# Hybrid decoder step on eight cores: memory keys and values by three split passes, and the recurrence without its mask

## The chip, the cores and the metric

The kernel runs as one program on the 8 cores of one Trainium2 chip. The metric is device time in microseconds (us) of the slowest core. Engines are named as in the profile: PE is TensorE, DVE is VectorE, ACT is ScalarE, POOL is GpSimd, SP is SyncE.

## The reference, cut to what matters

One step of a hybrid decoder layer: three token mixers (a gated linear recurrence, gated linear attention, a state-space scan), then cross attention over 256 memory tokens, then a gated feed-forward layer. The change touches the recurrence and the projections of the memory:

```python
def rg_lru_branch(x_in, gate_in, h0, conv_buf, conv_w, conv_b, wa, ba, wx, bx, lam):
...
    a = jnp.exp(log_a)
    u = jnp.sqrt(-jnp.expm1(2.0 * log_a)) * (i * xc).astype(jnp.float32)
    a_cum, h_from_zero = lax.associative_scan(_lru_combine, (a, u), axis=1)
    h = a_cum * h0.astype(jnp.float32)[:, None] + h_from_zero
...
def memory_kv(mem, g, wk, wv):
    b_, m_, _ = mem.shape
    mn = rmsnorm(mem, g)
    return ((mn @ wk).reshape(b_, m_, XA_HEADS, XA_HD), (mn @ wv).reshape(b_, m_, XA_HEADS, XA_HD))
```

All of it is float32. The memory is 256 x 1024, `wk` and `wv` are 1024 x 1024. Sequence length is 1024 (128 tokens are owned by each core, 896 come before them as context), width 1024, and the group of short samples adds 8 tokens per core.

## The kernel before, in words

Every engine runs an instruction stream that was written by hand; semaphores join them. `plan()` (L93) lists, in TensorE's order, the jobs (each takes one of 8 PSUM banks in turn) and the weight units (512 KB each, 128 x 8 x 128 floats), which SP loads into a ring of 6 slots: a unit is loaded once the unit six before it has been used (`used`, `w_half`).

The stretch around the change is the head of the program, some 250 us long. For t = 0 to 7 TensorE computes `lx{t}`, one eighth of the recurrence's input for all 1032 tokens, in three groups of 344 columns. It does so in three passes of split values: weights and input are each kept as a high part (`Wh`, `Hh`, type float32r) and a low part (`Wl`, `Hl`), and high*high + high*low + low*high are summed (`whole`, L629). In each period t from 1 to 7 the order on TensorE is `lx{t}`, the small gate matmuls of the recurrence for t-1 (`head_gates`, L719), one job of the memory (`FILL[t][0]`: keys `mk0` to `mk3`, values `mv0` to `mv2`) and one job for the owned tokens (`FILL[t][1]`). The memory jobs are plain float32 matmuls (`owned`, L643, for keys, with 256 columns; `memory`, L669, for values). Each float32 matmul stands in the trace as two instructions.

The other engines follow one period behind. ScalarE takes `lx{t}` out of PSUM (`conv_in`), makes the high part of the next `lx` weights (`make_hi`), computes the gates (`lru_gates`) and stores finished keys and values to DRAM (`put_memory`). VectorE makes low parts (`make_lo`: `Wl` is written over the raw unit), convolves (`conv`), and runs the recurrence as a scan along the free axis (`lru_scan`, L1771). In period 0 it also normalizes the memory (eight instructions at L1646 on the tile `GA`). GpSimd sits inside each recurrence: after VectorE's last product it clears the columns between prompt and sample, puts in the sample's start state and multiplies the 896 context columns of `U` by a mask `PMR` (L571 to L574), and VectorE's scan waits for it. The mask zeroes the inputs of those context tokens that a core does not have. GpSimd also stores the normalized memory to DRAM (`m_scr`, L578) and loads it back late (L605) for the last memory job `mv3`, which runs inside cross attention (L1131).

After period 7 come `r2`, `k0`, `gao`, `ga6`, `r3`, `ga5`, `k1`, `ga4`, `ga3`, and then the key tiles `kt0_0`, `kt0_1` and so on (`keys`, L766), which are again three split passes, of 256 columns, with PSUM banks shared with the `ga` jobs that VectorE reads in `log_gates` (L1820).

Of the kernel before, what the change touches and what calls it, by code (L numbers as in the profile page):

```python
# [21 lines left out]
F32 = mybir.dt.float32  # L22
# [6 lines left out]
NCORES = 8  # L29
P = 128  # L30
# [58 lines left out]
FILL = [[], ["mk0", "lg1"], ["mk1", "lg2"], ["mk2", "lg3"], ["mk3", "q0"], ["mv0", "q1"], ["mv1", "r0"], ["mv2", "r1"]]  # L89
# [4 lines left out]
def plan():  # L94
# [23 lines left out]
    for t in range(DT):  # L118
# [109 lines left out]
def turned(t):  # L228
# [16 lines left out]
RING_AT = {name: n for n, name in enumerate(RING)}  # L245
assert all(UAT[f"k{c}.0"] % SLOTS < SLOTS - 1 for c in range(2)) and RING_AT["k0.0"] % HI_SLOTS == 0
# [5 lines left out]
    "pq": (P, CT, NQ), "gn": (P, 2), "tm": (P, 2, SH), "pmt": (P, PT + 2), "pmr": (P, PRE),  # L252
# [6 lines left out]
def build_program():  # L259
# [4 lines left out]
    with ctx:  # L264
        def sb(name, shape):
# [112 lines left out]
        SQ0 = lb[5][:, 0:T]  # L378
        MRS = BF[:].rearrange("p i n -> p (i n)")[:, 0:M]
# [25 lines left out]
        m_scr = nc.dram_tensor("m_scr", [P, DT, M], F32, kind="Internal").ap()  # L405
# [143 lines left out]
        def _(pool):  # L549
# [54 lines left out]
            pool.wait_ge(S("mem_out"), 16)  # L604
            pool.dma_start(MEM3, m_scr).then_inc(S("kv_back"), 16)  # L605

        @block.tensor
        def _(pe):
# [48 lines left out]
            def memory(name):  # L657
                if name[:2] == "mk":
# [1647 lines left out]
```

## Time and profile before

| | |
|---|---|
| Median of 3 runs | 833.61 us (832.74 to 833.64) |
| Profiled execution, own time | 834.49 us |
| Its span on the slowest core (core 3) | 833.0 us; the cores 828.3 to 833.0 us |
| Mean granted TensorE clock, core 3 | 0.995 of full speed |
| TensorE busy, core 3 | 806.9 us of the span |

The profile page gives one execution as seen by the hardware profiler on the slowest core. Busy times are for that core; the time after a bar is idle time and what ended it. In a timeline a row is a start, a duration, an engine, a line and an operation, and the bracket behind it is the idle time before it with its releaser. Matmuls overlap, so a matmul's price is the distance between two starts and not its duration.

### The profile page before, as it was taken

Reading aid. Unit: us, or ns where it says so; the run is one execution under the profiler, and the core shown is the slowest. Engines: PE = TensorE matmul, PEld = TensorE weight load, DVE = VectorE, ACT = ScalarE, POOL = GpSimd, SP = SyncE. Lnnn points to the kernel's source line nnn. Section 1 sums busy time; section 2 is a strip of 40 time slices with the busy share of each in tenths; the row PEclk is TensorE's granted clock in tenths of the full one; section 3 lists DMA queues with packets and bytes.
Section 4 is the critical chain, followed back from the end, with each engine's and each line's share of the span. In section 5 each row is a group of like instructions: output and inputs, shape, how many; then the busy total and the mean of one; then the engine's idle time right before and its main releaser. Section 6 shows DMA issues by size and latency. Waiting matters only on the chain.

```text
span 833.0 us, 16101 instructions; the slowest of 8 cores (828.3 to 833.0 us)
## 1 busy us (share of the span) xinstructions
PE 806.9 (97%) x5806; PEld 753.2 (90%) x5806; DVE 385.6 (46%) x649; ACT 297.6 (36%) x540; POOL 29.9 (4%) x60
## 2 busy tenths in 40 slices
PE   3999999999989999999999999999999999999996
PEld 3899999999868988899899999999689989999996
DVE  3885576665464164201357666787352121222111
ACT  6746876866984142112323122222030121100100
POOL 1001101111110000000000000000100000000000
PEclk9999999999989999999999999999999999999999
DMA  8824543234401335224432324334978837888884
GB/s 232 264 76 153 153 139 106 90 112 139 164 27 63 106 124 149 92 102 155 150 114 78 127 77 127 103 114 136 304 247 264 267 102 252 267 278 291 285 272 145
DMA packets 39520, 134.16 MB, mean 161 GB/s; under 512 B 6177, under 2 KB 7201, under 8 KB 38802
## 3 DMA queue, kind: packets, MB, share of 16 engines
q1 hardware_dynamic: 35378, 119.20, 45.1%
q0 software_dynamic: 1520, 8.42, 3.1%
q10 hardware_dynamic: 2544, 5.51, 2.1%
q8 instruction: 48, 0.79, 0.4%
q14 instruction: 30, 0.25, 0.1%
HBM read 127.77 MB, written 5.34 MB: 160 GB/s over the span
## 4 chain that ended last, share of the span: by engine, by line
PE 92%; DMA 3%; ACT 2%; issue 2%; DVE 1%; POOL 0%; DVEq 0%; SPq 0%; ACTq 0%; POOLq 0%
PE PS L643 34%; PE PS L629 22%; PE PS L1172 5%; PE PS L766 5%; PE PS L807 5%; PE PS L688 3%; PE PS L669 3%; DMA W<-wch 2%; PE PS L620 2%; PE PS L719 2%; PE PS L828 2%; PE PS L1131 1%; DMA hX<-xP 1%; PE PS L895 1%; PE PS L775 1%
## 5 line engine op out<-in xcount | busy, mean ns | idle before, releaser
L629 PE MATMUL PS<-Hh,Wh 128*128 128x344 f32 x392 | 126.9, 324 | 0.0
L643 PEld LDWEIGHTS PS<-hO,W 128*128 128x128 f32 x1024 | 121.6, 190 | 4.6 <-issue 3.7
L629 PE MATMUL PS<-Hh,Wl 128*128 128x344 f32 x392 | 125.2, 319 | 0.0
L629 PE MATMUL PS<-Hl,Wh 128*128 128x344 f32 x392 | 125.2, 319 | 0.0
L643 PE MATMUL PS<-hO,W 128*128 128x136 f32 x1024 | 124.4, 280 | 0.0
L643 PE MATMUL PS<-L,W 128*128 128x136 f32 x832 | 97.7, 279 | 0.3 <-DVEq L2134 0.3
L643 PEld LDWEIGHTS PS<-L,W 128*128 128x128 f32 x832 | 96.9, 190 | 0.7 <-issue 0.7
L629 PEld LDWEIGHTS PS<-Hh,Wh 128*128 128x128 f32 x392 | 73.6, 188 | 0.7 <-issue 0.7
L629 PEld LDWEIGHTS PS<-Hl,Wh 128*128 128x128 f32 x392 | 73.7, 188 | 0.0
L629 PEld LDWEIGHTS PS<-Hh,Wl 128*128 128x128 f32 x392 | 73.7, 188 | 0.0
L1188 ACT ACTIVATE L<-PS 128x336 f32<-128x336 f32 (+3 forms) x96 | 31.9, 367 | 57.4 <-PE PS L777 24.4
L1188 ACT ACTIVATE L<-L 128x1035 f32<-128x1035 f32 (+2 forms) x20 | 19.2, 958 | 85.3 <-DVEq L2033 84.8
L1188 ACT ACT_TABLE_LOAD x28 | 35.9, 1283 | 22.2 <-DVEq L1756 7.3
L1172 PE MATMUL PS<-GA,W 128*128 128x136 f32 x352 | 41.9, 279 | 0.0
L1172 PEld LDWEIGHTS PS<-GA,W 128*128 128x128 f32 x352 | 41.3, 190 | 0.0
L1646 DVE SCALAR_TENSOR_TENSOR L<-L,PQ 128x1035 f32<-128x1035 f32 (+1 forms) x30 | 36.1, 1204 | 3.2
L1188 ACT ACTIVATE HTA<-HA 128x272 f32<-128x272 f32 (+1 forms) x16 | 6.0, 375 | 85.0 <-DVEq L2132 85.0
L643 PE MATMUL PS<-YB,W 128*128 128x136 f32 x288 | 34.7, 280 | 0.1
L643 PEld LDWEIGHTS PS<-YB,W 128*128 128x128 f32 x288 | 33.8, 190 | 1.0 <-issue 1.0
L1646 DVE SCALAR_TENSOR_TENSOR HA<-PS,HA 128x272 f32<-128x272 f32 (+1 forms) x16 | 5.9, 371 | 60.0 <-PE PS L1172 35.1
L766 PE MATMUL PS<-Wl,Hh 128*128 128x256 f32 x112 | 32.4, 289 | 0.0
L1646 DVE SCALAR_TENSOR_TENSOR L<-L,PV 128x1035 f32<-128x1035 f32 x24 | 31.1, 1297 | 2.6
(345 smaller groups left out, 1313.1 us busy)
## 6 DMA issues: line engine op xcount, KB each, us to landing
W<-wch SPq DMA_DIRECT2D x211, 512.0 KB, 5.0
hX<-xP SPq DMA_DIRECT2D x8, 516.0 KB, 11.5
XR<-xT ACTq DMA_DIRECT2D x5, 448.0 KB, 4.3
L<-xT ACTq DMA_DIRECT2D x3, 448.0 KB, 3.5
GA<-memT SPq DMA_DIRECT2D x2, 512.0 KB, 18.6
m_scr<-GA POOLq DMA_DIRECT2D x1, 1024.0 KB, 5.8
L<-vs POOLq DMA_DIRECT2D x1, 1024.0 KB, 14.5
HA<-kts POOLq DMA_DIRECT2D x1, 1024.0 KB, 18.2
```

Source lines behind the costliest of these rows:

```text
L620: return pe.transpose(out, in_, ident[0:n, 0:n])
L629: mm = pe.matmul(bank(f"{name}:{g}")[0:m, 0:n], A[:, k], X[:, k, c0:c0 + n], start=k + p == 0, stop=k == DT - 1 and p == 2)
L643: mm = pe.matmul(bank(job)[:, i * n:(i + 1) * n], raw(u)[:, k], X[:, k], start=k == 0, stop=k == DT - 1)
L669: mm = pe.matmul(out, MEM[:, k, m * P:(m + 1) * P], W[:, slots, k], start=k == 0, stop=k == DT - 1)
L688: mm = pe.matmul(bank(f"{name}:{g}")[0:m, 0:n], A[:, k], X[:, k, c0:c0 + n], start=k + p == 0, stop=k == DT - 1 and p == 2)
L719: done(pe.matmul(bank(name)[:, 0:GRP], WAX[r, t], lb[2 + t % 2][r, g * GRP:(g + 1) * GRP], start=True, stop=True), name)
L766: mm = pe.matmul(out, X[:, k, c * P:(c + 1) * P], B[:, 0:2, k], start=k + p == 0, stop=k == DT - 1 and p == 2)
L807: mm = pe.matmul(bank(f"gt{d}"), A, X, start=c == PT - 1 and p == 0, stop=c == 0 and p == 2)
L828: mm = pe.matmul(out, GTm[:, k, h * DK:(h + 1) * DK], W[:, slots, k], start=k == 0, stop=k == DT - 1)
L1172: mm = pe.matmul(bank(f"fd{t}")[:, 0:NO], raw(n)[:, j], F[:, k], start=k == 0, stop=k == FT - 1)
L1188: return act.activation(out, in_, func, **kw)
L1646: return dve.scalar_tensor_tensor(out=out, in0=in0, scalar=scalar, in1=in1, op0=op0, op1=op1)
```

## The change

1. The seven memory jobs of the head become three passes of split values (48 float32r matmuls of 256 columns in place of 16 float32 ones). The high parts of their weights (`MWh`) are cast by GpSimd (`memory_hi`), the low parts are subtracted on VectorE over the raw unit (`memory_lo`). The memory itself is split too: ScalarE makes the high part `MEMh` in two instructions, VectorE the low part `MEMl` in two. High and low parts lie in areas of the tile that are free at that time (`GA`, `KEA`, `MG`); the gate weights `WAX` move from `GA` to `XR`.
2. In period 1 `lg1` runs ahead of `mk0` (it was behind it), and `mk3` moves from period 4 to period 6, the values `mv0`, `mv1` one period up. On VectorE the normalization of the memory goes ahead of the first convolution (it was behind it).
3. The mask of the recurrence goes. Where GpSimd multiplied 896 columns of `U`, it multiplies 8 elements of `A` (the first of each block of 128), by a vector of 8, and clears one element of `A`, as soon as the squares of `A` are there (`a2`) and no longer after VectorE's product. The sample's start state is copied by VectorE. The block of `pmr` shrinks from 896 to 8 columns.
4. The memory is no longer stored and loaded back: `mv3` gets the raw memory from the input (L605 reads `memT`), VectorE multiplies it by the norm's weights in two instructions ahead of the first residual, and ScalarE applies the row scale `RSM` when it takes `mv3` out of PSUM (two instructions in place of one). For `RSM` the job `nm` gets two small matmuls more.
5. In the last recurrence `r_gate(2)` goes ahead of the wait for `a2`, and on ScalarE `r_tanh(3)` and the copy of `k0` go ahead of the last square root.

```diff
-FILL = [[], ["mk0", "lg1"], ["mk1", "lg2"], ["mk2", "lg3"], ["mk3", "q0"], ["mv0", "q1"], ["mv1", "r0"], ["mv2", "r1"]]
+FILL = [[], ["mk0", "lg1"], ["mk1", "lg2"], ["mk2", "lg3"], ["mv0", "q0"], ["mv1", "q1"], ["mk3", "r0"], ["mv2", "r1"]]
...
-        for name in FILL[t]:
+        for name in FILL[t] if t > 1 else reversed(FILL[t]):
             fill(name)
...
+            def memory_hi(t, i):
+                if t >= DT:
+                    return
+                u = UAT[f"{FILL[t][0]}.{i}"]
+                loaded(pool, u)
+                if t > 1 and i == 0:
+                    ready(pool, FILL[t - 1][0])
+                pool.tensor_copy(MWh[:, i], raw(u)).then_inc(S("mw_hi"), 1)
+                pool.wait_ge(S("mw_hi"), 2 * t - 1 + i)
+            pool.wait_ge(S("consts"), 1)
+            memory_hi(1, 0)
+            memory_hi(1, 1)
             pool.wait_ge(S("small_in"), 16 * 6)
             for t in range(DT):
-                pool.wait_ge(S("u_raw"), t + 1)
-                U, A = LRU_U[t % 2], LRU_A[t % 2]
-                link(pool.memset(U[:, LP:XS0], 0.0))
-                pool.tensor_copy(U[:, XS0 - 1:XS0], PV[:, t, V_H0:V_H0 + 1])
-                pool.memset(A[:, LP:XS0], 0.0)
-                link(pool.tensor_tensor(U[:, 0:PRE], U[:, 0:PRE], PMR, MUL))
-                pool.sem_inc(S("u"), 1)
...
+                memory_hi(t + 2, 0)
+                pool.wait_ge(S("a2"), t + 1)
+                A = LRU_A[t % 2]
+                starts = A[:, 0:LP:P]
+                link(pool.tensor_tensor(starts, starts, PMR, MUL))
+                link(pool.memset(A[:, XS0 - 1:XS0], 0.0))
+                pool.sem_inc(S("a_set"), 1)
+                memory_hi(t + 2, 1)
...
-            def memory(name):
-                if name[:2] == "mk":
-                    return owned(name, MEM, M)
+            def memory(t):
+
+                name = FILL[t][0]
                 u = UAT[f"{name}.0"]
-                loaded(pe, u)
-                loaded(pe, u + 1)
+                pe.wait_ge(S("mw_lo"), 2 * t)
                 begin(name)
                 for m in range(2):
...
+                    for k in range(DT):
+                        Xh, Xl = MEMh[k // 4][:, k % 4], MEMl[:, k]
+                        ms = slice(m * P, (m + 1) * P)
+                        if name[:2] == "mk":
+                            out, Al = bank(name)[:, m * M:(m + 1) * M], Wl[:, (u + m) % SLOTS, k]
+                            passes = ((MWh[:, m, k], Xh), (MWh[:, m, k], Xl), (Al, Xh))
+                        else:
+                            s = u % SLOTS
+                            out = bank(name)[:, m * CH:(m + 1) * CH].rearrange("p (s f) -> p s f", f=P)
+                            passes = ((Xh[:, ms], MWh[:, :, k]), (Xl[:, ms], MWh[:, :, k]), (Xh[:, ms], Wl[:, s:s + 2, k]))
+                        for p, (A, X) in enumerate(passes):
+                            mm = pe.matmul(out, A, X, start=k + p == 0, stop=k == DT - 1 and p == 2)
...
-            total("nm", [MSQ[0][:, 0]], M)
+            begin("nm")
+            pe.matmul(bank("nm")[:, 0:M], ones[:], MSQ[0][:, 0], start=True, stop=True)
+            for m in range(2):
+                mm = pe.matmul(bank("nm")[:, M + m * SH:M + (m + 1) * SH], MSQ[0][:, 0, m * P:(m + 1) * P], ones[:, 0:SH],
+                               start=True, stop=True)
+            done(mm, "nm")
...
+            def memory_lo(t, i):
+                if t >= DT:
+                    return
+                u = UAT[f"{FILL[t][0]}.{i}"]
+                dve.wait_ge(S("mw_hi"), 2 * t - 1 + i)
+                tt(Wl[:, u % SLOTS], raw(u), MWh[:, i].bitcast(F32), SUB).then_inc(S("mw_lo"), 1)
+
             def lru_scan(t):
...
+                if t == DT - 1:
+                    r_gate(2)
+                memory_lo(t + 2, 0)
                 dve.wait_ge(S("a2"), t + 1)
...
-                    r_gate(2)
+                memory_lo(t + 2, 1)
                 dve.wait_ge(S("umul"), t + 1)
                 link(tt(U[:, 0:XCW], U[:, 0:XCW], T1[:, 0:XCW], MUL))
-                dve.sem_inc(S("u_raw"), 1)
+                link(dve.tensor_copy(U[:, XS0 - 1:XS0], PV[:, t, V_H0:V_H0 + 1]))
                 if t == DT - 2:
                     r_gate(1)
-                dve.wait_ge(S("u"), t + 1)
+                dve.wait_ge(S("a_set"), t + 1)
...
+                if t == 0:
+                    for i in range(2):
+                        dve.wait_ge(S("mem_rs"), 2 + i)
+                        ks = slice(4 * i, 4 * i + 4)
+                        ins = tt(MEMl[:, ks], MEM[:, ks], MEMh[i][:].bitcast(F32), SUB)
+                    ins.then_inc(S("mem_n"), 1)
+                    memory_lo(1, 0)
+                    memory_lo(1, 1)
...
+            dve.wait_ge(S("kv_back"), 48)
+            for i in range(2):
+                ks = slice(4 * i, 4 * i + 4)
+                ins = tt(MEM3[:, ks], MEM3[:, ks], PV[:, ks, V_NMEM:V_NMEM + 1].broadcast_to([P, 4, M]), MUL)
+            ins.then_inc(S("mem_n"), 1)
             dve.wait_ge(S("xo_back"), 16)
```

The order on VectorE between the first convolution and the low part of `lx2` (the instruction `Wl<-W,Wh`; `GA` holds the memory, `HTA` the low-rank gate input, `GB` the GeLU's polynomial), before:

```order
L1730 COPY LCT<-L 128x3 [waits dve_chain]
L1731 COPY LCT<-L 128x3
L1646 SCALAR_TENSOR_TENSOR GA<-GA,PV,BF 128x256 [waits dve_chain,mem_rs]
L1646 SCALAR_TENSOR_TENSOR GA<-GA,PV,BF 128x256 x7
L1649 TENSOR_TENSOR HTA<-HTA,SG 48x1024 [waits ps_free3,ps_free4,ps_free5]
...
L1738 TENSOR_SCALAR GB<-GB 128x272 [waits dve_chain,g_sq]
L1649 TENSOR_TENSOR GB<-GB,YB 128x272 [waits dve_chain]
L1649 TENSOR_TENSOR Wl<-W,Wh 128x1024 [waits dve_chain,w_hi]
L1646 SCALAR_TENSOR_TENSOR YB<-GB,YB 128x272 [waits g_th]
```

And now:

```order
L1691 SCALAR_TENSOR_TENSOR GA<-GA,PV,BF 128x256 [waits dve_chain,ps_free0,ps_free1,ps_free2,mem_rs]
L1691 SCALAR_TENSOR_TENSOR GA<-GA,PV,BF 128x256 x7
...
L1775 COPY LCT<-L 128x3 [waits dve_chain]
L1776 COPY LCT<-L 128x3
L1694 TENSOR_TENSOR MEMl<-GA,MEMh_66 128x1024 [waits dve_chain,mem_rs]
L1694 TENSOR_TENSOR MEMl<-GA,MEMh_67 128x1024 [waits mem_rs]
L1694 TENSOR_TENSOR Wl<-W,MWh 128x1024 [waits mw_hi] x2
L1694 TENSOR_TENSOR HTA<-HTA,SG 48x1024 [waits ps_free3,ps_free4,ps_free5]
...
L1783 TENSOR_SCALAR GB<-GB 128x272 [waits dve_chain,g_sq]
L1694 TENSOR_TENSOR GB<-GB,YB 128x272 [waits dve_chain]
L1694 TENSOR_TENSOR Wl<-W,Wh 128x1024 [waits dve_chain,w_hi]
L1691 SCALAR_TENSOR_TENSOR YB<-GB,YB 128x272 [waits g_th]
```

On VectorE four subtractions of 1024 columns (two for `MEMl`, two for the weights of `mk0`) now stand between the memory's normalization and the low part of `lx2`, and the normalization stands ahead of the convolution that ends with the copies to `LCT`.

The order on GpSimd in the first recurrence (t = 0), which the scan of VectorE waits for (`KEA` holds the mask), before:

```order
L565 MEMSET HTA 32x1032 [waits pool_chain]
L571 MEMSET L 128x3 [waits small_in,u_raw]
L572 COPY L<-PV 128x1 [waits pool_chain]
L573 MEMSET L 128x3
L574 TENSOR_TENSOR L<-L,KEA 128x896
L578 DMA m_scr<-GA 128x2048 [waits pool_chain,mem_n]
```

And now:

```order
L569 MEMSET HTA 32x1032 [waits pool_chain]
L578 CAST MWh<-W 128x1024 [waits consts,w_in0]
L578 CAST MWh<-W 128x1024 [waits mw_hi,w_in1]
L578 CAST MWh<-W 128x1024 [waits mw_hi,small_in,w_in3,ps_ready6]
L589 TENSOR_TENSOR L<-L,KEA 128x8 [waits mw_hi,a2]
L590 MEMSET L 128x1 [waits pool_chain]
L578 CAST MWh<-W 128x1024 [waits pool_chain,w_in4]
```

GpSimd no longer waits for VectorE's product (`u_raw`) but for ScalarE's squares (`a2`); the product with the mask has 8 columns in place of 896, the store of the memory is gone, and casts of weight units, each behind a landed load (`w_in`) or a finished memory job (`ps_ready`), stand ahead of it and behind it.

## Rows read from the trace of the kernel before

**Rows 1.** The page's first part: busy time, share of the span, instructions of each engine.
```profile
PE 806.9 (97%) x5806; PEld 753.2 (90%) x5806; DVE 385.6 (46%) x649; ACT 297.6 (36%) x540; POOL 29.9 (4%) x60
```

**Rows 2.** Waits of TensorE, core 3: total, times, longest (us); the two in question.
```profile
PE PS L766 <- DVEq L1820: 2.8, 1, 2.8
PE PS L750 <- DVE RZ L1646: 1.1, 1, 1.1
```

**Rows 3.** Timeline of TensorE: start us, us, what; the jobs around lx2, mk1, mv1.
```profile
53.29 3.87 PE L643 MATMUL PS<-hO,W 128*128 128x136 f32 x32
...
70.48 0.41 PE L629 MATMUL PS<-Hh,Wh 128*128 128x344 f32 x1
...
83.92 7.17 PE L643 MATMUL PS<-GA,W 128*128 128x256 f32 x32
90.93 3.87 PE L643 MATMUL PS<-hO,W 128*128 128x136 f32 x32
...
180.22 7.41 PE L669 MATMUL PS<-W,GA 128*128 128x128 f32 x64
187.46 3.87 PE L643 MATMUL PS<-hO,W 128*128 128x136 f32 x32
```

**Rows 4.** TensorE's split job kt0_0, first, second and last of 24 matmuls; its weight loads.
```profile
238.82 0.39 PE L766 MATMUL PS<-Wh,Hh 128*128 128x256 f32 x1
239.04 0.28 PE L766 MATMUL PS<-Wh,Hl 128*128 128x256 f32 x1
...
241.66 0.28 PE L766 MATMUL PS<-Wl,Hh 128*128 128x256 f32 x1
...
L766 PEld LDWEIGHTS PS<-Wl,Hh 128*128 128x128 f32 x112 | 22.2, 198 | 0.0
```

**Rows 5.** Timeline of TensorE: the small sums of squares ahead of nm.
```profile
39.96 1.63 PE L697 MATMUL PS<-ones,L 128*128 128x16 f32 x14
```

**Rows 6.** Timeline of VectorE from the first convolution to the low part of lx2.
```profile
45.99 0.17 DVE L1649 TENSOR_TENSOR L<-L,RSX 128x8 f32<-128x8 f32 x1 [0.40 <-DVE PQ L1698]
...
53.13 3.26 DVE L1646 SCALAR_TENSOR_TENSOR GA<-GA,PV,BF 128x256 f32<-128x256 f32 x8 [0.36 <-DVE LCT L1731]
56.30 1.21 DVE L1649 TENSOR_TENSOR HTA<-HTA,SG 48x1024 f32<-48x1024 f32 x1
...
67.51 1.23 DVE L1649 TENSOR_TENSOR Wl<-W,Wh 128x1024 fp32r<-128x1024 f32 x1 [2.01 <-ACT Wh L1188]
```

**Rows 7.** GpSimd's groups of instructions, and the landing of weight loads (40 to 70 us).
```profile
L574 POOL TENSOR_TENSOR XR<-XR,KEA 128x896 f32<-128x896 f32 x4 | 8.5, 2122 | 0.0
...
L584 POOL COPY L<-SG 128x1024 f32<-128x1024 f32 x1 | 1.0, 1033 | 111.6 <-PE PS L807 111.6
...
DMA to landing us min/median/max: 3.5/3.8/4.7
```

**Rows 8.** Windows: us, busy time, PEclk, DMA: core 3 (246 to 251), core 0 (237 to 242).
```profile
246.00:251.00 5.00, 5.00 (x24) 4.96 (x24) 3.71 (x6) 2.47 (x5) 0.00 (x0) 0.51 0.00 0
...
237.00:242.00 5.00, 5.00 (x26) 4.43 (x24) 2.12 (x1) 4.73 (x8) 2.86 (x4) 0.66 0.08 19
```

**Rows 9.** Timelines of VectorE (end of the recurrence) and TensorE (kt0_1).
```profile
234.08 2.36 DVE L1649 TENSOR_TENSOR Wl<-W,Wh 128x1024 fp32r<-128x1024 f32 x2 [0.24 <-DVE XR L1646]
...
241.24 2.31 DVE L1771 TENSOR_TENSOR_SCAN L<-XR 128x1035 f32<-128x1035 f32 x1 [3.30 <-POOLq L575]
...
244.77 0.69 DVE L1646 SCALAR_TENSOR_TENSOR GA<-PS,KEA 128x512 f32<-128x512 f32 x1
...
245.82 0.55 PE L766 MATMUL PS<-Wh,Hh 128*128 128x256 f32 x1 [2.83 <-DVEq L1820]
```

**Rows 10.** Third load of the memory (GpSimd issue, landing) and VectorE's first residual.
```profile
594.74 0.56 POOL L605 DMA_DIRECT2D XR<-m_scr  x1 [9.10 <-PE PS L895]
...
XR<-m_scr POOLq DMA_DIRECT2D x1, 1024.0 KB, 22.0
...
637.16 0.44 DVE L1646 SCALAR_TENSOR_TENSOR HA<-PS,HA 128x272 f32<-128x272 f32 x1 [3.18 <-PE PS L643]
```

More of the change, by code:

```diff
@@ L245 @@
 RING_AT = {name: n for n, name in enumerate(RING)}
+assert all(UAT[f"mv{c}.0"] % SLOTS < SLOTS - 1 for c in range(3))
 assert all(UAT[f"k{c}.0"] % SLOTS < SLOTS - 1 for c in range(2)) and RING_AT["k0.0"] % HI_SLOTS == 0
@@ L656, in _ @@
             pe.wait_ge(S("consts"), 1)
-            def memory(name):
-                if name[:2] == "mk":
-                    return owned(name, MEM, M)
+            def memory(t):
+                name = FILL[t][0]
                 u = UAT[f"{name}.0"]
-                loaded(pe, u)
-                loaded(pe, u + 1)
+                pe.wait_ge(S("mw_lo"), 2 * t)
                 begin(name)
                 for m in range(2):
-                    for c0, slots in runs(u, 2):
-                        n = P * (slots.stop - slots.start)
-                        out = bank(name)[:, m * CH + c0 * P:m * CH + c0 * P + n].rearrange("p (s f) -> p s f", f=P)
-                        for k in range(DT):
-                            mm = pe.matmul(out, MEM[:, k, m * P:(m + 1) * P], W[:, slots, k], start=k == 0, stop=k == DT - 1)
+                    for k in range(DT):
[10 more added lines that the diff above has]
+                            mm = pe.matmul(out, A, X, start=k + p == 0, stop=k == DT - 1 and p == 2)
+                    if m == 0 and u in HALF_AT:
+                        mm.then_inc(S("w_half"), 1)
                 done(mm, name)
@@ L728, in _ @@
                 if t == 1:
-                    pe.wait_ge(S("mem_n"), 1)
-                memory(FILL[t][0])
+                    owned(FILL[t][1], hO)
+                    pe.wait_ge(S("mem_n"), 2)
+                memory(t)
                 if t == 1:
                     turn_dt()
-                owned(FILL[t][1], hO)
+                else:
+                    owned(FILL[t][1], hO)
             head_gates(DT - 1)
@@ L1123, in last_values @@
                 if m == 0:
+                    pe.wait_ge(S("mem_n"), 3)
                     begin("mv3")
@@ L1278, in _ @@
             act_to(RST[:], RST[:], ACT.Exp, scale=-1.0).then_inc(S("rs_t"), 1)
-            rsqrt(MRS, "nm", M, D)
+            ready(act, "nm")
+            rows = bank("nm")[:, M:M + 2 * SH].rearrange("p (c h) -> p c h", h=SH)[:, :, 0]
+            act_to(RSM, rows, ACT.Ln, bias=EPSC[:], scale=1.0 / D)
+            link(act_to(MRS, bank("nm")[:, 0:M], ACT.Ln, bias=EPSC[:], scale=1.0 / D))
+            act.sem_inc(ps_free[JOB["nm"][0]], 1)
+            act_to(RSM, RSM, ACT.Exp, scale=-0.5)
+            link(act_to(MRS, MRS, ACT.Exp, scale=-0.5))
             act.sem_inc(S("mem_rs"), 1)
@@ L1621, in _ @@
             ready(act, "mv3")
-            link(act_to(VM[:, :, 3 * XD:4 * XD], pair("mv3", M), ACT.Copy))
+            for m in range(2):
+                link(act_to(VM[:, m, 3 * XD:4 * XD], pair("mv3", M)[:, m], ACT.Copy, scale=RSM[:, m:m + 1]))
             act.sem_inc(ps_free[JOB["mv3"][0]], 1)
@@ L1786, in _ @@
                             ready(dve, f"l{x}{t - 2}:{g}")
-                conv(t, [PV[:, t, V_CW + j:V_CW + j + 1] for j in range(CW)], PV[:, t, V_CB:V_CB + 1], 0, LCT[:, t], "lct")
-                dve.sem_inc(S("conv"), 1)
                 if t == 0:
@@ L1793, in _ @@
                     ins.then_inc(S("mem_n"), 1)
+                conv(t, [PV[:, t, V_CW + j:V_CW + j + 1] for j in range(CW)], PV[:, t, V_CB:V_CB + 1], 0, LCT[:, t], "lct")
+                dve.sem_inc(S("conv"), 1)
+                if t == 0:
[6 more added lines that the diff above has]
+                    memory_lo(1, 1)
                     for g in range(3):
```

61 lines of the change are left out of this document (34 added, 27 removed).

## The prediction

> **What bounds the kernel now.** I read the page's first part first: TensorE is busy 97% of the span [rows 1], so a change pays through TensorE's own instructions or through the few places where it waits. The list of TensorE's waits shows two of them in the stretch that the change touches, 1.1 and 2.8 us, both on VectorE, at the end of the head [rows 2]. All else that the change takes from GpSimd, VectorE or ScalarE is worth something only there, or costs something where a new wait for them appears. So I next read TensorE's timeline by jobs, for the price of a memory job now; then the split jobs that are already in the kernel, for its price after; then VectorE's timeline at both ends of the head.
>
> **Memory jobs.** In the timeline `mk1` runs from 83.92 to the start of `lg2` at 90.93, 7.01 us; five more of the seven are of this kind, and `mv1`, whose weights wrap around the ring, takes 7.24 (180.22 to 187.46) [rows 3]: 6 x 7.01 + 7.24 = 49.30 us. The three-pass form with 256 columns is there already: in `kt0_0` the first start is 0.22 us ahead of the second, and the other 22 follow at (241.66 - 239.04) / 22 = 0.119 us [rows 4]. A new job has 48 of them: 0.22 + 47 x 0.119 = 5.81 us, seven take 40.67. The gain is **8.63 us**, all of it on the path while TensorE waits for nothing. A rule of the Trainium skill would make it larger: "FP8 and Floating Point Precision", TensorE Precision Notes, has true float32 as four passes, so that three would cost three quarters, 5.26 us a job as an estimate, and the sum below would be 3.9 us lower. The row of `kt0_0` speaks against it, since 5.81 us is what 48 such matmuls take here; I go by the row.
>
> **`nm`** gets two matmuls of 16 columns, four instructions in the trace's count; 14 like them take 1.63 us [rows 5], so **+0.47 us**, ahead of `lx1`.
>
> **A new wait at `lx2`.** On VectorE the normalization (53.13 to 56.30) and the convolution (45.99 to 53.13) change places, which leaves the instruction behind them at 56.30 [rows 6]. In between now stand four subtractions of 1024 columns, 2.36 us a pair [rows 9]: 4.72 us. VectorE now was idle for 2.01 us ahead of the low part of `lx2` at 67.51, so it was through with what comes before at 65.50 [rows 6]; now that is 70.22, and the low part ends at 71.45. TensorE now starts `lx2` at 70.48 [rows 3]; with `nm` and the shorter `mk0` it would be ready at 70.48 + 0.47 - 1.20 = 69.75. It waits **1.70 us**. Other waits here have cover: the convolution ends 3.17 us later, still about 1 us ahead of the gate matmuls that read it (they start at about 57.1, which is `lg0` at 53.29 plus its job [rows 3], and 0.47 later in the change); the weights of `mk0` are subtracted by 61, and TensorE, now with `lg1` first, wants them at about 63. The second weight unit of `mk0` is loaded once `lx1` is through, at 53.29 + 0.47, lands 3.8 us later, at 57.6, and is cast by GpSimd. No trace of before shows that cast. Its bounds are a plain copy of the same size, 1.03 us, and a two-input instruction, 2.12 x 1024 / 896 = 2.42 us [rows 7]; I take 1.03, as it has one input. With either it is done by 60.0, and VectorE comes to it at 59.8, so its price is 0 to 0.2.
>
> **The clock after that wait.** Behind the wait of 2.8 us core 3's TensorE has a granted clock of 0.51, its lower level (1.2 GHz), for 5.00 us, in which 24 matmuls of `kt0_1` start [rows 8]; at 0.119 they would take 2.86, so the price was 2.1 us. On core 0 the window 237 to 242, behind a wait of the same place as core 3's 1.1 us, shows 0.66: 5.00 x 0.34 = 1.7 us lost. A wait of 1.70 us behind the tiny transposes of `dtt` lies between; its price is 0 to 2.1. I take **+1.7**, core 0's, since the slowest of eight cores sets the time.
>
> **Periods 2 to 7** have room: VectorE gets 2 x 1.18 us a period, loses the wait for GpSimd of some 3 us in each scan (3.30 in the last [rows 9]), and its low parts for the next `lx` stand some 10 us ahead of their use. I charge nothing; without this cover at most the 2.36 us of a period would show.
>
> **The end of the head.** VectorE's last scan starts at 241.24 after 3.30 us of waiting for GpSimd; from it follow `log_gates` at 244.77 and, freed by that, `kt0_1` at 245.82 [rows 9]. The wait for GpSimd goes, since `a2` is there before the low parts of `k0` at 234.08; a copy and two pauses, about 0.4 us, take its place. So this chain ends 2.9 us earlier. Counted from `lx7`, TensorE comes 1.20 us earlier by `mv2` alone, which is in the 8.63 already; the rest, **-1.7 us**, is new. The 1.1 us wait (for `r_gate(2)`, now ahead of the wait for `a2`) goes too, but `kt0_1` still waits for VectorE, so that is no gain of its own. Bounds: 0 (ScalarE becomes late instead; its last square root moves 0.8 us back) to -3.9, both waits of [rows 2]. The low clock behind `kt0_1` I leave as it is, with a bound of -2.1.
>
> **Late part.** `mv3`'s memory is loaded as before (issue 594.74, landing 22.0 us later, 616.7); VectorE's two products of 1.2 us fall into the 3.18 us that it now idles ahead of the first residual at 637.16 [rows 10]. 0; should they come late, at most 2.4.
>
> **Sum:** -8.63 + 0.47 + 1.70 + 1.70 - 1.70 = -6.46 us. The profiled execution took 834.49 us, so 828.0; its time is 0.88 above the median of the runs, 833.61, from which the sum gives **827.1 us**.
>
> **Rivals.**
>
> *The clock holds.* If 1.70 us of waiting leave the clock up, and the shorter wait at `kt0_1` does as well, 1.7 and 2.1 us more are gained: 823.3. For it: core 3's 1.1 us wait was not followed by a low clock at once. Against: core 0's was [rows 8].
>
> *Casts and VectorE exclude each other.* VectorE's subtractions read two tiles in SBUF, and GpSimd's casts read SBUF too. If one stands while the other runs, each cast puts 1.03 us into VectorE's chain. Two casts lie ahead of the low part of `lx2`: the second of `mk0` at 57.6 and the first of `mk1`, which starts when `mk0` is through at 69. The wait at `lx2` grows by 2.06: 829.2. Later periods have cover, and no cast is left at the end. Nothing in the trace of before speaks for or against it: GpSimd's mask ran while VectorE waited for it. The Trainium skill's page "SBUF — State Buffer" (SBUF: two separate sides) states such an exclusive lock between the two engines; no row here shows it.
>
> *The weight loads set the pace.* Each matmul of a split job has a new stationary operand, and a load of one is busy 198 ns [rows 4]. If in the new jobs, where the two high-part passes of a key job share one operand and the third takes another from the raw ring, matmuls follow at that pace, a job takes 48 x 0.198 = 9.5 us, seven 66.5 against 49.30, and `lx2` no longer waits: 833.61 + 17.2 + 0.5 = 851, **slower**. It decides from 49.30 / 7 / 48 = 0.147 us a matmul on. Against it: `kt0_0` changes its operand with every matmul and keeps 0.119.
>
> **Chances.** Forecast 0.47 (its own range 825.4 to 828.8, the end of the head giving 0 to 3.4), clock holds 0.20, exclusion 0.25, weight loads or another new wait of this size 0.05, and 0.03 that several small waits eat the gain to within 0.2% (1.7 us), which is about what a measurement of this kernel can tell from no change. The range takes in the first three: from 822.5, the clock held and the end a little better, to 830.5, exclusion with 1.3 us less at the end. Faster 0.92, same 0.03, slower 0.05.
>
> **What would show it.** The seven memory jobs at 5.8 us with starts 0.119 apart; a wait of TensorE ahead of `lx2` of 1.7 us (3.8 with exclusion, and then casts of over 1.1 us or subtractions of over 1.3 us beside each other), with a granted clock under 1 behind it; no wait for `r_gate(2)`, and one of about 2 us at `kt0_1`; VectorE's scans right behind their products. I am wrong if a job takes over 6.5 us, if TensorE waits for low parts (`mw_lo`) in later periods, or if the first residual comes late.

## The result, and the profile after

The change takes 827.43 us (median of 4 runs, 826.98 to 829.61) against 833.28 (4 runs of the kernel before beside them, 832.74 to 833.64): ratio 0.9934, 95% interval 0.9919 to 0.9949, so 5.85 us less. Forecast were 827.1 us and a range of 822.5 to 830.5. The profiled execution is the longest of the four, 829.61 us, with a span of 828.0 on core 6 (cores 822.3 to 828.0). Totals are given only of executions without long stretches of a lowered clock; `pool_copies`, `act_cast`, `late_cast`, `keep_busy`, `early_low` and `after_again` had none such (nor had the kernel before beside four of them, 882.67 us in one execution), so of these only rows up to 262 us are read, from cores ahead of such a stretch or without one.

The page's first part of the changed kernel, beside [rows 1]:

```profile
PE 800.8 (97%) x5890; PEld 752.6 (91%) x5890; DVE 416.0 (50%) x675; ACT 298.3 (36%) x544; POOL 39.5 (5%) x57
```

Its waits of TensorE on core 6 (total, times, longest), beside [rows 2]:

```profile
PE PS L644 <- DVE Wl L1694: 3.6, 1, 3.6
PE PS L796 <- DVEq L1883: 1.2, 1, 1.2
...
PE PS L658 <- DVE RZ L1691: 0.5, 1, 0.5
```

The waits in question have changed place. The one for `r_gate(2)` at the `ga` jobs is gone, that at `kt0_1` (line 766 before, 796 now) went from 2.8 to 1.2 us, and ahead of `lx2` (line 644) there is a new one of 3.6 us, the same on all eight cores. A small one, 0.5, stands ahead of `k0`, whose bank `r_gate` frees later.

The timeline of TensorE at the places of [rows 3] and at the end of the head:

```profile
42.13 0.52 PE L727 MATMUL PS<-ones,MG 128*128 128x16 f32 x4
42.50 0.40 PE L644 MATMUL PS<-Hh,Wh 128*128 128x344 f32 x1
...
63.38 0.37 PE L690 MATMUL PS<-MEMh,MWh 128*128 128x256 f32 x1
...
69.24 0.69 PE L635 MATMUL PS<-ident,HTA 16*128 16x16 f32 x9
73.54 0.62 PE L644 MATMUL PS<-Hh,Wh 128*128 128x344 f32 x1 [3.61 <-DVE Wl L1694]
...
76.83 0.38 PE L644 MATMUL PS<-Hh,Wl 128*128 128x344 f32 x1
...
240.90 0.55 PE L796 MATMUL PS<-Wh,Hh 128*128 128x256 f32 x1 [1.18 <-DVEq L1883]
...
246.44 0.38 PE L796 MATMUL PS<-Wh,Hh 128*128 128x256 f32 x1
```

`mk0` runs from 63.38 to 69.24, 5.86 us, with starts 0.12 apart; the seven jobs together take 40.65 us against 49.30. Then TensorE idles until 73.54. From there it is 3.29 us to the twelfth start at 76.83, 0.30 us a matmul, and 0.16 us from then on: the lower clock. In the window below, the number behind POOL's busy time, 0.76, is the granted share of full speed:

```profile
72.00:79.00 7.00, 5.46 (x25) 5.50 (x26) 5.35 (x7) 5.76 (x7) 2.35 (x3) 0.76 0.11 42
```

VectorE and GpSimd ahead of that wait, core 6, beside [rows 6]:

```profile
56.53 2.36 DVE L1694 TENSOR_TENSOR MEMl<-GA,MEMh 128x1024 fp32r<-128x1024 f32 x2 [0.36 <-DVE LCT L1776]
58.81 3.19 DVE L1694 TENSOR_TENSOR Wl<-W,MWh 128x1024 fp32r<-128x1024 f32 x2
...
69.66 0.85 DVE L1775 COPY LCT<-L 128x3 f32<-128x3 f32 x1
...
72.05 1.23 DVE L1694 TENSOR_TENSOR Wl<-W,Wh 128x1024 fp32r<-128x1024 f32 x1 [0.26 <-DVE GB L1694]
...
57.83 1.97 POOL L578 CAST MWh<-W 128x1024 fp32r<-128x1024 f32 x1 [16.17 <-DMA W<-wch]
69.44 1.04 POOL L578 CAST MWh<-W 128x1024 fp32r<-128x1024 f32 x1 [9.65 <-PE PS L690]
```

Two subtractions take 2.36 us together (56.53), but 3.19 where the cast of 57.83 falls beside them, and that cast takes 1.97 instead of the 1.04 of 69.44. Beside the cast of 69.44 even VectorE's copy of three columns takes 0.85 us instead of 0.17. So `lx2`'s low part starts at 72.05.

At the end of the head VectorE's last scan no longer waits 3.30 us for GpSimd, but 0.17 for VectorE's own copy of the start state, as the trace shows beside [rows 9]:

```profile
236.33 2.31 DVE L1826 TENSOR_TENSOR_SCAN L<-XR 128x1035 f32<-128x1035 f32 x1 [0.17 <-DVE XR L1822]
```

**Where the time went**, by starts, from core 3 before to core 6 now: `nm`, ahead of `lx1`, +0.37; then, counted from `lx1` (41.77 before, 42.50 after), seven memory jobs -8.65; wait at `lx2` +3.61; low clock behind it 13.05 - 11.50 = +1.55 (from `lx2`'s start to its gate matmuls, 86.59 now, 81.98 before); from `lx7` to `kt0_1` -3.26, of which 1.20 is `mv2`'s and counted above, so -2.06; a shorter low clock in `kt0_1` -0.79 (from `kt0_1` to `kt0_2` 5.54 us, before 6.33). Sum -5.97, against -5.85 measured. The last term hangs on the cores compared: before, cores 3 and 5 take 6.33 and 6.53 us from `kt0_1` to `kt0_2` and the six others 5.54 to 5.58; in the change six cores take 5.50 to 5.58, and cores 4 and 5 take 4.07 and 4.06.

### The profile page after: what moved, and what is told of

Its sections match the earlier page's. It is cut to its first block, busy times and chain, and to the rows that moved or that the text cites. A ratio compares the mean times of both kernels' runs of the same rounds, so it can differ in the third digit from the quotient of the medians.

```text
span 828.0 us, 16346 instructions; the slowest of 8 cores (822.3 to 828.0 us)
## 1 busy us (share of the span) xinstructions
PE 800.8 (97%) x5890; PEld 752.6 (91%) x5890; DVE 416.0 (50%) x675; ACT 298.3 (36%) x544; POOL 39.5 (5%) x57
## 4 chain that ended last, share of the span: by engine, by line
PE 86%; DVE 5%; ACT 3%; DMA 3%; issue 3%; DVEq 0%; SPq 0%; ACTq 0%
PE PS L658 30%; PE PS L644 21%; PE PS L1203 5%; PE PS L796 5%; PE PS L837 5%; PE PS L690 4%; PE PS L711 3%; DMA W<-wch 2%; PE PS L635 2%; PE PS L858 2%; PE PS L747 1%; DVE L L1691 1%; ACT L L1219 1%; DMA hX<-xP 1%; PE PS L1162 1%
## 5 line engine op out<-in xcount | busy, mean ns | idle before, releaser
L1691 DVE SCALAR_TENSOR_TENSOR L<-L,PV 128x1035 f32<-128x1035 f32 x24 | 33.0, 1377 | 2.6
```

Of the source, the lines that this page charges most:

```text
L1691: return dve.scalar_tensor_tensor(out=out, in0=in0, scalar=scalar, in1=in1, op0=op0, op1=op1)
```

## The experiments

**Theory A**: GpSimd's casts and VectorE's instructions exclude each other; that is why the wait at `lx2` is 3.6 us and not 1.7, and together with the low clock behind it, it is time lost. Its rivals: VectorE's own new work makes the wait, casts or not (C); what is gained at `lx2` is waited for elsewhere (B, G); the clock does not hang on that wait (D); the mask was not what bound the end of the head (E); the old mask costs something else as well (F).

### Extra copies on GpSimd, in the kernel before (pool_copies)

```diff
...
+            pool.wait_ge(S("conv"), 1)
+            for _ in range(10):
+                link(pool.tensor_copy(XR[:, 2800:3500], XR[:, 2080:2780]))
             for t in range(DT):
                 pool.wait_ge(S("u_raw"), t + 1)
```

> The kernel before with ten extra copies of 128x700 by GpSimd, in a tile that nothing reads, beside VectorE's work from conv(0) on. Theory A (the two engines exclude each other where VectorE reads two tiles or copies): VectorE's two-input instructions beside the copies take up to a whole copy (about 0.8 us) longer, single-input ones from the accumulators do not, and copies that meet a VectorE instruction take up to 1.2 us longer. Rival C (they only share what both need, or nothing): all keep their times, 1.24 us for 1035 columns with two inputs.

Timelines of VectorE and GpSimd, core 4:

```profile
51.43 7.36 DVE L1651 SCALAR_TENSOR_TENSOR GA<-GA,PV,BF 128x256 f32<-128x256 f32 x8 [0.36 <-DVE LCT L1736]
58.71 1.78 DVE L1654 TENSOR_TENSOR HTA<-HTA,SG 48x1024 f32<-48x1024 f32 x1
...
60.49 0.73 DVE L1654 TENSOR_TENSOR L<-L,RSX 128x8 f32<-128x8 f32 x1
61.15 1.21 DVE L1654 TENSOR_TENSOR L<-L,SG 128x1024 f32<-128x1024 f32 x1
...
51.41 9.80 POOL L572 COPY XR<-XR 128x700 f32<-128x700 f32 x10 [15.97 <-DVEq L1793]
```

The normalization's eight instructions stood at 53.13 to 56.30 before [rows 6], 3.17 us; here they take 7.28, up to the next start at 58.71. The product of 1024 columns behind them takes 1.78 instead of 1.21, and one of 8 columns 0.73 instead of 0.15. That is 5.25 us for ten of VectorE's instructions, 0.5 to 0.6 us each, where A had expected up to 0.8. Behind the last copy the next product takes 1.21 again. GpSimd pays as well: most copies take 0.77 us, but the last, which starts at 59.54 beside the product of 1024 columns, takes 1.66. So the two engines take turns, instruction by instruction, and the one that comes second waits for the other's. The Trainium skill's page "SBUF — State Buffer" (SBUF: two separate sides) states such an exclusive lock, held for the whole instruction; this trace agrees, with those 5.25 us. The half of rival C that has nothing excluded falls.

### One cast on ScalarE (act_cast, act_cast_b)

```diff
             memory_hi(1, 0)
-            memory_hi(1, 1)
...
                     gelu_in(0)
...
+                    act_to(MWh[:, 1], raw(UAT["mk0.1"]), ACT.Copy).then_inc(S("mw_hi"), 1)
```

> The changed kernel with the other cast ahead of lx2 (second half of mk0's weights) on ScalarE instead of GpSimd, at about the same time. Theory A (GpSimd's casts and VectorE's two-input instructions exclude each other, ScalarE's do not): the two subtractions beside it take 2.36 instead of 3.19 us, the wait ahead of lx2 falls from 3.6 to about 2.8 us, total about 826.6 us (ratio 0.992). Rival C (the subtractions only wait for the weights to land, whoever casts them): they take 3.2 us or start later, the wait stays at 3.6 us, total 827.4 or, with ScalarE's gates 1.1 us later, more.

> Once more the changed kernel with the second cast of mk0 on ScalarE instead of GpSimd, on another chip. Theory A (the cast's exclusion with VectorE is paid ahead of lx2 and nowhere else): the wait there is 0.8 to 1.7 us shorter than in the changed kernel beside it and so is the total, about 826.2 us. Rival G (VectorE's and ScalarE's work between lx1 and lx5 is the bound, and TensorE's wait only stands where it is met first): the wait ahead of lx2 gets shorter, the gate matmuls behind lx3 or lx4 wait instead, and the total stays within 0.6 us of the changed kernel's.

In the first of the two, core 0 shows the subtractions at 2.49 us, and a wait of 1.9 us at `lx2`; but TensorE was ready there only 28.4 us after `lx1`'s start, in the change 27.43, so that wait is no measure. The second stood beside the changed kernel itself:

> The changed kernel itself once more, as the measure for the other runs beside it: 827.4 us (ratio 0.9934), wait ahead of lx2 3.6 us.

TensorE's wait ahead of `lx2` on core 1 is 3.6 us in after_again, as in the change, and in act_cast_b:

```profile
PE PS L644 <- DVE Wl L1697: 3.0, 1, 3.0
```

The timeline of VectorE on that core of act_cast_b, ahead of the wait:

```profile
56.57 2.48 DVE L1697 TENSOR_TENSOR Wl<-W,MWh 128x1024 fp32r<-128x1024 f32 x2
...
67.31 1.09 DVE L1786 TENSOR_SCALAR GB<-GB 128x272 f32<-128x272 f32 x1 [0.36 <-DVE LCT L1779]
```

The pair takes 2.48 us where after_again's takes 3.19. The copy into `LCT` is now through ahead of the other cast, but that cast falls on the next instruction, which takes 1.09 us in place of 0.30. The wait is 3.01 instead of 3.61 us, and from `lx1` to `kt0_1` it is 197.65 us (40.26 to 237.91) instead of 198.41 (40.94 to 239.35). Its times are 826.16 and 826.98 us. So a cast on ScalarE does not hold VectorE, as A says, and what it saves arrives at `kt0_1`: 0.76 us, a little less than A expected and more than G, whose waits at the gate matmuls don't appear.

### The other cast behind lx2 (late_cast)

```diff
-                memory_hi(t + 2, 0)
+                if t:
+                    memory_hi(t + 2, 0)
...
+                if t == 0:
+                    memory_hi(2, 0)
                 memory_hi(t + 2, 1)
```

The subtraction `memory_lo(2, 0)` moves with it.

> The changed kernel with one cast of GpSimd (first half of mk1's weights) moved from beside VectorE's copy into LCT to behind a2(0), and its subtraction moved with it to a place behind lx2's low part. Theory A (casts and VectorE's instructions exclude each other, and that makes the wait ahead of lx2 longer): the copy into LCT takes 0.17 instead of 0.85 us, the wait ahead of lx2 falls from 3.6 to about 2.9 us, total about 826.7 us (ratio 0.9925). Rival C (VectorE's own added instructions alone make the wait): the wait stays at 3.6 us and the total at 827.4.

The wait is 1.9 to 2.0 us on cores 0 to 3, but on that chip TensorE came later to it, so the number alone says little. The run beside it, keep_busy, has the cast where the change has it and is the measure. VectorE's timelines on core 0, late_cast, then keep_busy, from the copy into `LCT` on:

```profile
67.41 0.17 DVE L1778 COPY LCT<-L 128x3 f32<-128x3 f32 x1
...
68.42 0.44 DVE L1697 TENSOR_TENSOR GB<-GB,YB 128x272 f32<-128x272 f32 x1
69.13 1.23 DVE L1697 TENSOR_TENSOR Wl<-W,Wh 128x1024 fp32r<-128x1024 f32 x1 [0.26 <-DVE GB L1697]
```

```profile
68.53 0.17 DVE L1780 COPY LCT<-L 128x3 f32<-128x3 f32 x1
...
69.55 1.08 DVE L1699 TENSOR_TENSOR GB<-GB,YB 128x272 f32<-128x272 f32 x1
70.90 1.23 DVE L1699 TENSOR_TENSOR Wl<-W,Wh 128x1024 fp32r<-128x1024 f32 x1 [0.27 <-DVE GB L1699]
```

In both, the copy is through in 0.17 us; the cast meets `GB`'s product in keep_busy, 1.08 us against 0.44. From the copy to `lx2`'s low part it is 1.72 us without the cast and 2.37 with it (2.39 in the change, 69.66 to 72.05). That is the 0.7 us that A expected, paid by another instruction than the one it named.

### TensorE kept busy in the wait (keep_busy)

```diff
+                if t == 2:
+                    i, n = JOB["lx2:0"]
+                    pe.wait_ge(ps_free[i], n)
+                    for j in range(26):
+                        pe.matmul(bank("lx2:0")[:, 0:CH], Hh[:, j % DT, 0:P], Hh[:, j % DT, 0:CH], start=True, stop=True)
                 split(pe, f"lx{t}")
```

> The changed kernel with 26 extra matmuls of 256 columns, whose result is overwritten, ahead of TensorE's wait for lx2's low part: they fill about 3.1 of the 3.6 us. Theory A (the low clock in lx2 comes from TensorE's idling and costs about 1.6 us by itself): the end of the wait stays at about 73.5 us, lx2's matmuls follow at 0.157 us from the first on, total about 825.9 us (ratio 0.991). Rival D (the clock falls whatever TensorE does there, or the loss is made up by a later wait): total 827.4.

The timeline of TensorE on core 0, the extra matmuls in one row, and under it the window behind them:

```profile
69.62 3.37 PE L754 MATMUL PS<-Hh 128*128 128x256 f32 x26
72.83 0.32 PE L644 MATMUL PS<-Hh,Wh 128*128 128x344 f32 x1
```

```profile
72.00:80.00 8.00, 8.00 (x55) 8.00 (x54) 6.22 (x8) 6.37 (x9) 2.39 (x3) 1.00 0.10 35
```

The same kind of window in late_cast, where TensorE starts again at 70.61 after 2.0 us on core 0 (first line) and at 71.02 after 2.0 us on core 1 (second line):

```profile
70.00:75.00 5.00, 4.39 (x19) 4.42 (x20) 2.30 (x5) 3.77 (x5) 1.36 (x2) 0.66 0.18 71
70.00:75.00 5.00, 3.98 (x25) 4.01 (x26) 2.71 (x5) 3.90 (x4) 1.25 (x1) 1.00 0.27 102
```

With the extra matmuls the clock stays at 1.00 on cores 0 to 3, and `lx2`'s matmuls start 0.16 us apart; in the change, behind 3.6 us of idling, the clock in 72 to 79 us is 0.65 to 0.77 on all eight cores. So the low clock comes from the idling, as A says, and D's first half falls. Behind 2 us of idling it is not certain: in late_cast cores 0 and 2 show 0.66, cores 1 and 3 1.00.

Those four cores also bear on D's second half. With the clock held, cores 1 and 3 reach `lx3` 1.5 to 2.1 us sooner after `lx2`. But then their gate matmuls behind `lx3` take 2.99 and 3.01 us by starts instead of 1.94, and those behind `lx4` 2.38 and 2.40. From `lx1` to `kt0_1` they need 199.91 and 199.34 us, cores 0 and 2 199.75 and 199.44: there a later wait makes up for the clock. In keep_busy the gate matmuls keep their 1.94 us; whether its 1.55 us come back in the total stays open.

### The low part of lx2 early (early_low), and all three edits (best)

```diff
                     act.wait_ge(S("prep"), 1)
+                    make_hi("lx2")
...
-                if 1 < t < DT - 1:
+                if 1 <= t < DT - 1:
                     make_lo(f"lx{t + 1}")
...
```

> The changed kernel with lx2's high part ahead of ScalarE's gates of chunk 0 and its low part ahead of VectorE's conv(1), where it waits for nothing. Theory A (the wait ahead of lx2, 3.6 us, and the low clock behind it, about 1.6 us, are all lost time that comes from where VectorE's chain puts the low part): the wait and the low clock go, and the total falls by about 5 us to 822.4 us (ratio 0.987). Rival B (VectorE and ScalarE are the bound of this stretch, so what lx2 no longer waits for is waited for at lx3 or at the gates of chunk 1, as conv(1) and the gates end 1.1 to 1.2 us later): a new wait of 2 us or more at one of these, total 825 to 827.4.

In early_low no wait is left at `lx2`, and the clock in 72 to 80 us is 1.00 on cores 0 to 3, but on core 0 the gate matmuls behind `lx3` wait 1.9 us for ScalarE's copies out of PSUM, and by starts they take 4.61 us instead of 1.94. best has the cast on ScalarE as well, and takes these copies ahead of `dt_logs`:

```diff
+                if t == 3:
+                    dt_logs()
...
-                if t == 2:
-                    dt_logs()
```

> The changed kernel with three edits: lx2's high part ahead of ScalarE's gates of chunk 0 and its low part ahead of VectorE's conv(1); the second cast of mk0 on ScalarE; ScalarE's logarithms of dt behind its copies of lx3 out of the accumulators instead of ahead of them. Theory A: no wait at lx2, no low clock behind it, none of the 1.9 us that the run with the early low part showed at the gate matmuls behind lx3: total 822 to 823 us (ratio 0.987). Rival B (what is gained at lx2 is waited for at another place of the head): 825 to 827.4.

Its timelines of TensorE, ScalarE and VectorE at the gate matmuls behind `lx4`, core 3:

```profile
128.15 1.43 PE L747 MATMUL PS<-L,XR 64*128 64x345 f32 x8
130.66 0.81 PE L747 MATMUL PS<-L,XR 64*128 64x345 f32 x2 [1.07 <-ACTq L1332]
132.38 0.81 PE L747 MATMUL PS<-L,XR 64*128 64x345 f32 x2 [0.90 <-ACT L L1219]
133.12 0.39 PE L690 MATMUL PS<-MWh,MEMh 128*128 128x256 f32 x1
...
127.50 1.28 ACT L1219 ACT_TABLE_LOAD   x1 [3.47 <-DVEq L1814]
...
131.79 0.79 ACT L1219 ACTIVATE L<-PS 128x344 f32<-128x344 f32 x2
...
125.23 2.08 DVE L1694 SCALAR_TENSOR_TENSOR L<-KEA,L 128x1035 f32<-128x1035 f32 x1
```

No wait at `lx2`, no low clock there; and still its one time is 827.36 us, and from `lx1` to `kt0_1` core 3 takes 197.54 us (42.22 to 239.76), against 198.40 in the change. Of the 5.2 us, 0.9 are left. By starts the account closes: the gate matmuls behind `lx2`, `lx3` and `lx4` take 2.29, 2.95 and 4.97 us (the last from 128.15 to 133.12) instead of 1.94 each, 4.4 us in all; the idle times in brackets show only part of that. On cores 0 and 4 the clock falls behind these waits too, and they take 199.1 us (in the change cores 1 and 3 take 199.4 and 199.3, the others 198.2 to 198.4).

Behind `lx4` TensorE waits for banks that ScalarE empties at 131.79; ScalarE had idled 3.47 us for VectorE, whose instruction of 125.23 is the recurrence's first for that period and takes 2.08 us beside a cast. **So B holds, and A's "all of it lost time" falls**: between `lx1` and `lx5` the chain of VectorE and ScalarE, with what GpSimd takes from VectorE, sets the pace. TensorE's wait at `lx2` is where it is met first. That VectorE's work binds in it is read from these rows, and the next run tests it.

### mk0 in the old form (mk0_old)

If VectorE's work binds, less of it must help, even at the price of a slower job on TensorE.

```diff
-            memory_hi(1, 0)
-            memory_hi(1, 1)
...
+                    owned("mk0", MEM, M)
...
-                memory(t)
+                if t > 1:
+                    memory(t)
...
-                    memory_lo(1, 0)
-                    memory_lo(1, 1)
```

The two subtractions for `MEMl` move behind `dt_add`, ahead of scan 0.

> The changed kernel with mk0, the first of the seven memory jobs, in the form of before (plain float32 weights and memory, 7.0 us): its two casts and two subtractions are gone, and the memory's low parts are subtracted after mk0, in front of scan 0. Theory A (four subtractions and two casts ahead of lx2 make the wait): no wait at lx2 and no low clock behind it, -5.2 + 1.2 = -4.0 us, total about 823.4 us. Rival G (VectorE's and ScalarE's work between lx1 and lx5 is the bound): of the 5.2 us only what VectorE no longer does (2.4 us of subtractions and up to 0.8 of exclusion) is gained, 1.2 goes to the slower job, and waits appear at the gate matmuls behind lx3 or lx4: 825 to 827 us.

Measured: ratio to before 0.9908, 95% interval 0.9892 to 0.9924, times 824.05 to 824.78 us. It beats the change (0.9934) by about 2.2 us by the ratios. Their intervals just overlap (0.9924 and 0.9919), but on the same chip all its times lie under act_cast_b's lower one, 826.16. Its waits of TensorE on core 0 at `kt0_1` and at the gate matmuls, under them the windows of `lx2` and of `kt0_1`, and the gate matmuls behind `lx3` with the start of the next job:

```profile
PE PS L797 <- DVEq L1883: 0.9, 1, 0.9
...
PE PS L744 <- ACT L L1220: 0.5, 2, 0.3
```

```profile
72.00:80.00 8.00, 8.00 (x53) 8.00 (x52) 7.22 (x7) 2.92 (x4) 2.12 (x3) 1.00 0.13 51
237.00:242.00 5.00, 4.14 (x28) 3.19 (x26) 3.70 (x6) 4.54 (x9) 0.00 (x0) 1.00 0.02 3
```

```profile
104.75 2.01 PE L744 MATMUL PS<-L,XR 64*128 64x345 f32 x10
107.04 0.81 PE L744 MATMUL PS<-L,XR 64*128 64x345 f32 x2 [0.27 <-ACT L L1220]
107.78 0.39 PE L687 MATMUL PS<-MEMh,MWh 128*128 128x256 f32 x1
```

No wait at `lx2`, and on core 0 the clock stays up at both places (at `kt0_1` on five cores, 0.66 on cores 2, 4 and 7). From `lx1` to `kt0_1` it is 196.51 us (41.78 to 238.29), 1.9 us less than in the change. That is the number of G's sum (2.4 and 0.8 gained, 1.2 paid, so -2.0) and not A's -4.0, and 0.9908 of 833.28 is 825.6 us, inside G's 825 to 827. But it comes about in another way.

At `lx3` all of A's 4.0 us are gained: from `lx1` to `lx3` it takes 51.46 us (41.78 to 93.24), in the change 55.43 (42.50 to 97.93). Then the gate matmuls behind `lx3` take 3.03 us (104.75 to 107.78; in the change 1.94, 109.45 to 111.39) and those behind `lx4` 2.99, and 2.1 us are lost again, at the place that G named. The list, with 0.5 us, shows only part of it. That `mk0`'s slower form costs 1.2 us on top, as in G's sum, is not shown: TensorE comes the later to these gates by it. From `lx1` to `lx5`, past the gates, it is 99.32 us (41.78 to 141.10), in best 100.33 (42.22 to 142.55) and in the change 101.18 (42.50 to 143.68). So 2.4 us of VectorE's work less bring the chain through 1.0 us sooner than in best: its work binds, but not alone. On core 0 `kt0_1`, at full clock, takes 3.0 us (238.29 to 241.30) where the change's on core 6 takes 4.5 (240.90 to 245.38).

### The two halves alone (mask_only, memory_only)

mask_only is the kernel before with the recurrence's edit alone; memory_only is the change with the old mask put back, and with both casts of a period ahead of it, where in the change one stands behind GpSimd's part of the recurrence.

> The kernel before with the recurrence's part of the change alone: the starts of the decay are multiplied by 8 columns of flags, no product with the mask over 896 columns and no wait of VectorE for it. Theory A: memory jobs keep 7.01 us; VectorE's last scan follows its product by 0.2 to 0.6 us instead of 3.3; the waits at the end of the head shrink, TensorE reaches kt0_1 some 2.5 to 2.9 us earlier, and the total falls by 2 to 3 us against before, to about 830.7 us (ratio 0.997). Rival E (the end of the head was bound by ScalarE or by r_gate as much as by the mask): less than 1 us, 832.5 to 833.3.

> The changed kernel with the mask of before put back (product over 896 columns and its wait), the memory jobs as in the change. Theory A: seven jobs of 5.8 us, the wait ahead of lx2 and the low clock behind it as in the change (3.6 and 1.6 us), and at the end of the head a wait at kt0_1 longer than the change's 1.2 us by about 3 us: total 830.3 us (ratio 0.9965), so that the two parts together give what the change gives. Rival F (the mask's product now also falls on VectorE's instructions and lengthens its chain in every period): 831 or more, with new waits in the middle of the head.

mask_only: ratio 0.9953 (0.9935 to 0.9971), 829.82 to 830.24 us, by that 3.9 us less. Its last scan on VectorE, and under it TensorE's wait for `r_gate(2)`, core 0:

```profile
237.55 2.31 DVE L1770 TENSOR_TENSOR_SCAN L<-XR 128x1035 f32<-128x1035 f32 x1 [0.17 <-DVE XR L1766]
```

```profile
PE PS L749 <- DVE RZ L1645: 1.1, 1, 1.1
```

The scan waits 0.17 us, for the copy ahead of it, and TensorE has no wait at `kt0_1` any more; the 1.1 us for `r_gate(2)` stay, with a lowered clock behind them (0.88 from 235 to 240 us on core 0; 1.00 on core 4). From `lx1` to the start of `kt0_2` core 0 takes 206.69 us, before 209.54, 2.85 us less, which is inside A's 2 to 3. Rival E falls.

memory_only: ratio 1.0057 (1.0027 to 1.0086), 838.07 and 838.39 us, by that 4.8 us **more** than before, where 3.0 less was expected. Its longest wait of TensorE in the head's later periods, core 2, and under it the timelines of VectorE and GpSimd there:

```profile
PE PS L748 <- DVE RZ L1692: 6.0, 1, 6.0
```

```profile
208.43 2.31 DVE L1827 TENSOR_TENSOR_SCAN L<-XR 128x1035 f32<-128x1035 f32 x1 [2.91 <-POOLq L593]
...
211.61 0.44 DVE L1692 SCALAR_TENSOR_TENSOR RZ<-RZ,PS 128x272 f32<-128x272 f32 x1 [0.26 <-DVE YB L1692]
...
206.16 2.08 POOL L592 TENSOR_TENSOR XR<-XR,KEA 128x896 f32<-128x896 f32 x1
```

The memory jobs are as short as in the change. But VectorE's scans 0 to 5 wait 2.9 to 3.3 us each for GpSimd's mask, the new subtractions and what the casts take stand in the same chain, and at 212 us TensorE waits 6.0 us for a bank that `r_gate(1)` frees behind such a scan. That these add up to the loss is read from the rows; no run takes them apart. Rival F has the number and its new waits in the head, but not the mechanism: the mask's product runs at 206.16 while VectorE waits for it, and holds nothing up beside that. A's sum for this run falls with it. The two parts are not two gains that add: by the ratios, -3.9 and +4.8 would make +0.9, and together (0.9934) they give -5.5. With the mask's wait left in, the memory's part has no room on VectorE.

## Why the prediction was right, and where it failed

**Memory jobs**: right. 5.81 us and 8.63 forecast, 5.81 and 8.65 measured. (`mk0` took 7.10 us before, 59.03 to 66.13, and not 7.01 as counted; these 0.09 us are in neither number.) The rule of four passes, by which a job was estimated at 5.26 us ("FP8 and Floating Point Precision", TensorE Precision Notes, in the Trainium skill), does not fit: 40.65 us for seven. `nm` was +0.47, measured +0.37. The rival of the weight loads is out.

**The new wait at `lx2`**: the place and VectorE's own four subtractions were right, the size was not: 1.70 us forecast, 3.61 measured. From `lx1`'s start to that of the low part it was to be 27.98 us and was 29.55 (42.50 to 72.05). Of the 1.57 us, 0.83 are the cast beside the subtractions and 0.68 the one beside the copy. TensorE was ready where it was expected (27.43 us after `lx1`, forecast 27.51); most of the rest, 0.26, is the pause from the low part's end to the first matmul. The failed step is the price of the casts: the second of `mk0` was put at 0 to 0.2 us and the first of `mk1` at nothing, as if a cast ran beside VectorE for free. They cost VectorE 1.51 us. That is the rival of exclusion, which had 0.25 and put 2.06 us on this wait; its total of 829.2 is off, as it kept the forecast's end of the head.

**The clock behind it**: +1.7 forecast, +1.55 measured; keep_busy shows that it is the idling. **The low clock in `kt0_1`**, left as it was, is 0.79 shorter between the two cores compared, but about as long as before on most cores.

**Periods 2 to 7**: "I charge nothing" held, as the gate matmuls take 1.94 us in each of them. That the mask's wait is what gave the room fits memory_only, 4.8 us more than before in all. But the room was not there for every start: it was enough because TensorE comes 5.2 us late from `lx2`. Where it comes earlier (best, mk0_old), the gate matmuls behind `lx3` and `lx4` take 1.0 to 3.0 us longer.

**The end of the head**: -1.7 forecast, -2.06 measured, and `kt0_1` waits 1.2 us, not about 2. **Late part**: 0, as forecast; VectorE's two products take 2.36 us from 630.08, and the first residual, at 633.08, waits for TensorE.

So the total came out 0.3 us from the forecast by luck: two misses cancel, +1.8 us at `lx2` and its clock, against -1.2 at the end, of which 0.79 are a clock that differs from core to core.

Not settled: how much of mk0_old's gain is the casts and how much the subtractions, since it takes both away at once, and how much of the gates' waits is ScalarE's own work.

## What to carry to other kernels

Before moving a cast to GpSimd because it idles, look at what VectorE does at that time: a cast or copy of GpSimd's is paid by VectorE's instruction beside it, and where VectorE sets the pace that is TensorE's time. A wait that appears at one place may stand for an engine that is late over several periods: taking away the wait (best) gave about 0.9 of 5.2 us on six cores and none on two, taking away work (mk0_old) gave 2.2 us, though TensorE's own job got 1.2 us longer. To see where a gain is lost, go by the starts of the jobs: the list of waits showed 0.5 of 2.1 us in mk0_old. And of two edits in one change, try each alone: here one made the other possible.

## What the runs showed of the hardware

- Exclusion does not need two long instructions, nor two inputs: VectorE's copy of three columns took 0.85 us beside a cast instead of 0.17, and one with a single tile and scalars 1.09 instead of 0.30. The pause is paid by whoever comes second: a copy of GpSimd's took 1.66 us behind a product of VectorE's, and 0.77 otherwise.
- Equal waits can leave different clocks. Behind 2.0 us at `lx2` late_cast's core 0 showed 0.66 in the five microseconds from 70, its core 1 1.00. Behind 1.19 us at `kt0_1`, act_cast_b's core 1 held a clock of 1.00 in the five microseconds from 237, and its core 0, behind 1.17 us, 0.66 from 239.
